# One conditioning section per layer computed inside the output projection instead of the route stage, and four spare expert chunks requested elsewhere

**Trace summary.** The page is one execution under the profiler, slowest core; times in us unless marked ns, Lnnn a source line. Parts: engine busy times, 40 slices in busy tenths (PEclk is TensorE's granted clock), DMA queues, the critical chain, the costliest instruction groups (busy, mean ns, idle before and its releaser), DMA issues.

```text
span 1334.4 us, 22176 instructions
## 1 busy us (share of the span) xinstructions
PE 1211.1 (91%) x8966; PEld 926.1 (69%) x8966; DVE 645.5 (48%) x1503; ACT 440.0 (33%) x1049; POOL 167.2 (13%) x208
## 2 busy tenths in 40 slices
PE   5899987999999999899999879999999888889986
PEld 2787854788888967666666449875998865555652
DVE  1544786464345453422222185578767645324334
ACT  3533366533334351000010175356666610000001
POOL 1810000111010210100010221000111100000001
PEclk9899999999999999999999999999999889999998
DMA  9995145423323279999999996338664989999995
GB/s 354 315 354 172 64 140 188 148 95 95 95 95 127 96 266 418 364 404 412 415 378 386 398 253 156 117 123 278 194 187 133 361 327 418 419 416 414 385 374 190
DMA packets 131832, 351.15 MB, mean 263 GB/s; under 512 B 23054, under 2 KB 84726, under 8 KB 108561
## 3 DMA queue, kind: packets, MB, share of 16 engines
q1 hardware_dynamic: 118144, 317.69, 64.4%
q0 software_dynamic: 12304, 30.37, 6.8%
q10 hardware_dynamic: 1280, 1.66, 0.4%
HBM read 330.53 MB, written 28.86 MB: 269 GB/s over the span
## 4 chain that ended last, share of the span: by engine, by line
PE 80%; DVE 8%; DMA 4%; issue 4%; ACT 2%; POOL 1%; SPq 0%; DVEq 0%; ACTq 0%; POOLq 0%
PE banks L1030 34%; PE banks L1288 16%; PE banks L1302 8%; PE banks L1280 6%; PE banks L1211 4%; PE banks L964 3%; PE banks L1136 2%; PE banks L1151 2%; PE banks L1121 1%; DMA expert_rows<-arena,rows_u 1%; DMA ring<-in_w_in 1%; DMA ring<-in_w_mod 1%; DMA ring<-in_w_e_up 1%; DVE w_lo_r L2044 1%; DVE arena L2463 1%
## 5 line engine op out<-in xcount | busy, mean ns | idle before, releaser
L2044 DVE TENSOR_TENSOR w_lo_r<-ring,w_hi_r 128x256 fp32r<-128x256 f32 x480 | 223.0, 475 | 229.5 <-ACT w_hi_r L1643 228.3
L1643 ACT ACTIVATE w_hi_r<-ring 128x256 fp32r<-128x256 f32 x480 | 197.5, 416 | 302.7 <-PE banks L1030 255.3
L1288 PE MATMUL banks<-ring,arena 128*64 128x256 f32 x2016 | 230.9, 381 | 28.1 <-issue 14.1
L1030 PE MATMUL banks<-h_hi_r,w_hi_r 128*128 128x512 f32 (+1 forms) x640 | 221.0, 345 | 6.7 <-DVE h_lo_r L1990 6.5
L1288 PEld LDWEIGHTS banks<-ring,arena 128*64 128x64 f32 x2016 | 162.0, 137 | 86.6 <-issue 36.7
L1030 PE MATMUL banks<-h_lo_r,w_hi_r 128*128 128x512 f32 (+1 forms) x640 | 219.2, 343 | 0.0
L1030 PE MATMUL banks<-h_hi_r,w_lo_r 128*128 128x512 f32 (+1 forms) x640 | 219.1, 342 | 0.0
L1030 PEld LDWEIGHTS banks<-h_hi_r,w_hi_r 128*128 128x128 f32 x640 | 121.7, 190 | 23.7 <-ACT arena L1613 5.0
L1030 PEld LDWEIGHTS banks<-h_lo_r,w_hi_r 128*128 128x128 f32 x640 | 121.8, 190 | 13.8
L1030 PEld LDWEIGHTS banks<-h_hi_r,w_lo_r 128*128 128x128 f32 x640 | 121.6, 190 | 13.9
L1302 PE MATMUL banks<-ring,att 128*64 128x512 f32 x424 | 118.2, 601 | 13.9 <-DVE att L2448 7.4
(11 more groups left out here) (274 smaller groups left out, 1714.6 us busy)
## 6 DMA issues: line engine op xcount, KB each, us to landing
ring<-in_w_e_gate SPq DMA_DIRECT2D x64, 1024.0 KB, 9.7
ring<-in_w_e_up SPq DMA_DIRECT2D x62, 1024.0 KB, 9.0
ring<-in_w_e_down SPq DMA_DIRECT2D x53, 1024.0 KB, 11.4
ring<-in_w_mod SPq DMA_DIRECT2D x48, 1024.0 KB, 5.8
ring<-in_w_in SPq DMA_DIRECT2D x38, 1024.0 KB, 8.1
expert_rows<-att POOLq DMA_DIRECT2D x23, 512.0 KB, 20.3
ring<-in_w_o SPq DMA_DIRECT2D x8, 1024.0 KB, 5.2
ring<-in_w_branch SPq DMA_DIRECT2D x8, 640.0 KB, 4.6
```

Of the source, the lines that this page charges most:

```text
L1030: ins = mm(out_ap, a, b, start=k == 0 and p_ == 0, stop=k == KD - 1 and p_ == 2)
L1288: ins = mm(banks[e * CAP:(e + 1) * CAP, bank, 0:DE], x[:, k, e * CAP:(e + 1) * CAP], w[:, k * DE:(k + 1) * DE], start=k == 0, stop=k == KD ...
L1643: fn(w_hi[:, u % AHEAD, :, :], chunk(key)[:, q * KU:(q + 1) * KU, :], ACT.Copy).then_inc(w_hi_ready, 1)
L2044: v.tensor_tensor(w_lo[:, u % AHEAD, :, :], chunk(key)[:, q * KU:(q + 1) * KU, :], w_hi[:, u % AHEAD, :, :].bitcast(F32), ALU.subtract).th ...
```

**Timings so far.**

- median of 3 runs: 1338.72 us (1332.54 to 1340.43)
- span of the profiled execution, first to last instruction: 1334.4 us
- PE busy: 1211.1 us, 91% of the span
- DVE, ACT, POOL busy: 48%, 33%, 13%
- PE's share of the chain that ended last: 80%
- moved by DMA: 351 MB, mean 263 GB/s

**Task.**

```python
def reference(...):
    for l in range(2):
        mod = (silu_c @ w_mod[l] + b_mod[l])[:, None, :]         # latent tokens
        modc = silu_cc @ w_mod[l] + b_mod[l]                      # context tokens
        sh_a, sc_a, gt_a, sh_f, sc_f, gt_f = jnp.split(mod, 6, axis=-1)
        h = modln(x, g_attn[l], sh_a, sc_a)                       # and the same for context
        y, yc = token_mixers(h, hc, ...)                          # ends with  m @ w_o
        x = x + gt_a * y
        h2 = modln(x, g_ffn[l], sh_f, sc_f)
        yt = hier_moe(h2, ...)      # router, then 32 experts of 3 matrices of 1 MiB each
        x = x + gt_f * yt
    return rmsnorm(x, g_final)      # layer 1 has only the 256 latent tokens from the mixers' output on
```

**Modification.** In each layer one section moves from the route stage into the first chunk of the output projection: (1, 1) in layer 0 and (1, 5) in layer 1. Its four chunks stand in the stream right behind chunk 0 of the projection. PE computes it after the sixth of that chunk's eight units, in bank 4, and DVE takes it out after it has split the first four units of chunk 1. In layer 0, what is left, (1, 0), is spread over the route stage: two quarters before the third tile is turned, one before `ranks`, one after the fourth tile. Four spare chunks get another place in SP's queue: in layer 0 the up of expert 25 (before chunk 1 of the projection) and spare 2 (before the last two chunks of (1, 0)), both from after the first expert gates; in layer 1 the up of expert 25 (before chunk 1) and spares 2 and 5 (after the input projection), all from after chunk 3 of the projection. (Spare 0 moves with the up of expert 25.)

```diff
-MOD_ROUTE = [[(0, 5), (1, 1), (1, 0)], [(1, 5)]]
+MOD_WO = [(1, 1), (1, 5)]
+MOD_ROUTE = [(0, 5), (1, 0)]
...
-        out += [("wo", l, c) for c in range(4)]
-        out += [("mod", k, 4 * sec + j) for k, sec in MOD_ROUTE[l] for j in range(4)]
+        out += [("wo", l, 0)] + [("mod", 1, 4 * MOD_WO[l][1] + j) for j in range(4)]
+        out += [("wo", l, c) for c in (1, 2, 3)]
+        if l == 0:
+            out += [("mod", k, 4 * sec + j) for k, sec in MOD_ROUTE for j in range(4)]
...
-        ROUTE_BANK = {(0, 5): 7, (1, 1): 7, (1, 0): 6, (1, 5): 7}
+        ROUTE_BANK = {(0, 5): 7, (1, 1): 4, (1, 0): 6, (1, 5): 4}
...
             def load_spare_up(l):
 
+                sp.wait_ge(branch_done, 24 * (l + 1))
...
-                    if j == AT[("wo", l, 3)] + 1:
+                    if l and j == AT[("in", 1, IN_ORDER[-1])] + 1:
+                        load_spare(1, 2)
+                        load_spare(1, 5)
+                    if j == AT[("wo", l, 1)]:
                         load_spare(l, 0)
-                        if l:
-                            load_spare(l, 2)
-                            load_spare_up(1)
-                            load_spare(1, 5)
+                        load_spare_up(l)
                     if j == AT[("wo", l, 3)] + 1 + SLOTS:
-                        for b in (1, 3, 4) if l else (1,):
+                        for b in (1, 3, 4) if l else (1, 2):
                             load_spare(l, b)
...
-                        else:
-                            load_spare(0, 2)
-                            load_spare_up(0)
...
             def out_proj(l):
 
+                def section():
+
+                    pe.wait_ge(gated, 24 * l + 18 + 3)
+                    for j2 in range(4):
+                        mod(*MOD_WO[l], j2)
+
                 for c in range(4):
...
+                        if r == ROUTE_BANK[MOD_WO[l]]:
+                            pe.wait_ge(mod_out, MOD_AT[MOD_WO[l]] + 1)
...
-                    split_units(("wo", l, c), outs, val_sides, wo_done, (m_lo_ready, 8 * l) if c == 0 else None)
+                    split_units(("wo", l, c), outs, val_sides, wo_done, (m_lo_ready, 8 * l) if c == 0 else None,
+                                section if c == 0 else None, 5)
...
-                for k, sec in MOD_ROUTE[l][1 - l:2 - l]:
-                    for j2 in range(4):
-                        mod(k, sec, j2)
+                    mod(1, 0, 0)
+                    mod(1, 0, 1)
+                    turn_rows((2,))
+                    mod(1, 0, 2)
                 ranks(l)
                 if l == 0:
-                    turn_rows((2, 3))
-                for k, sec in MOD_ROUTE[l][2 - l:]:
-                    for j2 in range(4):
-                        mod(k, sec, j2)
+                    turn_rows((3,))
+                    mod(1, 0, 3)
                 experts(l)
...
                     split_ahead(split_w, ("wo", l, c), ("wo", l, c + 1) if c < 3 else None)
+                    if c == 0:
+                        mod_add(*MOD_WO[l])
...
-                    mod_add(*MOD_ROUTE[l][1 - l])
```

More of the change, by code:

```diff
@@ L114 @@
 MOD_IN = [[(0, 2), (0, 4), (0, 3)], [(1, 2), (1, 4), (1, 3)]]
-MOD_ROUTE = [[(0, 5), (1, 1), (1, 0)], [(1, 5)]]
-MODS = [(0, 1), (0, 0)] + MOD_IN[0] + MOD_ROUTE[0] + MOD_IN[1] + MOD_ROUTE[1]
+MOD_WO = [(1, 1), (1, 5)]
+MOD_ROUTE = [(0, 5), (1, 0)]
+MODS = [(0, 1), (0, 0)] + MOD_IN[0] + [MOD_WO[0]] + MOD_ROUTE + MOD_IN[1] + [MOD_WO[1]]
 MOD_AT = {key: n for n, key in enumerate(MODS)}
@@ L766, in _ @@
                     j += 1
-                    if j == AT[("wo", l, 3)] + 1:
+                    if l and j == AT[("in", 1, IN_ORDER[-1])] + 1:
+                        load_spare(1, 2)
+                        load_spare(1, 5)
+                    if j == AT[("wo", l, 1)]:
                         load_spare(l, 0)
-                        if l:
-                            load_spare(l, 2)
-                            load_spare_up(1)
-                            load_spare(1, 5)
+                        load_spare_up(l)
                     if j == AT[("wo", l, 3)] + 1 + SLOTS:
-                        for b in (1, 3, 4) if l else (1,):
+                        for b in (1, 3, 4) if l else (1, 2):
                             load_spare(l, b)
[L776 to L779, removed]
-                        else:
-                            load_spare(0, 2)
-                            load_spare_up(0)
+                    if l and j == AT[("eg", 1, 3)] + 1:
+                        load_spare(1, 7)
+                        load_spare(1, 6)
                     if j == AT[("in", 0, 2)]:
@@ L1016, in turn_xn, with split_units @@
                         ins.then_inc(h_turned, 1)
-            def split_units(key, outs, sides, done, rows=None, halfway=None):
+            def split_units(key, outs, sides, done, rows=None, halfway=None, pause=UNITS // 2):
                 for q in range(UNITS):
@@ L1034, in split_units @@
                         ins.then_inc(unit_done, 1)
-                    if halfway and q == UNITS // 2:
+                    if halfway and q == pause:
                         halfway()
@@ L1343, in first_x @@
                     for k in (0, 1, 2, 3, 4, 5, 7, 6):
-                        for key in MOD_ROUTE[l][1 - l:]:
-                            if tt == 0 and k == ROUTE_BANK[key]:
-                                pe.wait_ge(mod_out, MOD_AT[key] + 1)
+                        if l == 0 and tt == 0 and k == ROUTE_BANK[(1, 0)]:
+                            pe.wait_ge(mod_out, MOD_AT[(1, 0)] + 1)
                         mm(banks[:, k, 0:SEQ], th_hi[:, tt, k * P:(k + 1) * P], picked[:, tt, :], start=tt == 0, stop=False)
@@ L2625, in _ @@
                 if l == 0:
-                    mod_add(*MOD_ROUTE[0][2])
+                    mod_add(1, 0)
                     rest_rows(0, range(4))
```

**Estimate beforehand.** PE was taken as the clock outside the experts, with transfers and PE close together inside them. Layer 0's +2.5 us and layer 1's +3.7 made +6.2, moving the median from 1338.72 to 1344.9 us, range 1336 to 1351.

**Outcome.** The edit hardly moved the run time (+0.41%).

The changed kernel takes 1343.99 us in the median (13 runs, 1340.16 to 1347.74) against 1339.6 us for the kernel before, run beside it (13 runs). The ratio is 1.0041, with a 95% interval of 1.0027 to 1.0055: slower by 4.4 us between the medians and 5.5 by the ratio (3.6 to 7.4), clear of zero and less than the 1% that the prediction took for the least that can be told. The profiled execution spans 1341.3 us, 6.9 more than the one before.

The account below looks back on a forecast made before the run.

Parts of the forecast that it names:

- Section in the projection: First projection chunk, both layers: the section stands behind PE's wait, so its whole length is added, +3.7 us each.
- Bank 4: Layer 0, start of projection chunk 1: PE waits for DVE to take the section out of the bank, +1.4 us.
- Chunk 1 behind the spares: Layer 1's projection: chunk 1, requested later, lands by about 1039, before its fourth split is wanted by about 1043: nothing.
- the cover: Layer 1's projection: the section's 3.7 us delay PE enough to hide chunk 1's lateness; without it PE waits.
- Layer 0's route: Layer 0's route stage: `first_x` starts earlier but waits at its eighth matmul for DVE, -0.95 us.
- Layer 1's route: Layer 1's route stage: 0.7 us freed, set against low clock in ranks and start of `first_x`: 0.
- rival 2: Layer 1: the low clock lasts through `first_x` into the first gate product, +4.9 us, 1349.8; chance 11%.
- The spares: Layer 0's experts: without 2 MiB queued ahead, the up product of pair 1 no longer waits, -1.56 us; layer 1 nothing.
- rival 1: Experts' stage: transfers set the pace from the first request, -10 us per layer at most, 1319 to 1325; chance 3%.
- rival 5: Both layers' experts are bound by a rate, so PE's work moves but not the end: 0, 1338.7; chance 8%.
- Rival 4: Section overlaps its neighbours, experts' stream absorbs layer 0, layer 1 gains 0.7: +2 to +3 us, 1341; chance 20%.
- rival 3: Layer 1: the low clock holds through two expert pairs, adding 14 us or more, 1358; chance 3%.

Follow-up runs that it names:

- 1: `after` with the section placed after the fourth unit of the first projection chunk instead of the sixth: 1340.01 us, 1.001 of the kernel before.
- 12: The kernel of 6 with the section back behind the sixth unit: 1345.81 us, 1.0036 of the kernel before.
- 3: The kernel before with only the new places of the spares, section not moved: 1341.59 us, 1.001 of the kernel before.
- `after`: The changed kernel with all the edits of the change, against the kernel before: 1343.99 us, ratio 1.0041.
- 4: `after` with the spares back at their old places, so only the section moves: 1346.38 us, 1.005 of the kernel before.
- 11: The kernel before with only layer 0's up of expert 25 requested behind projection chunk 3 and spare 2 later still: 1339.39 us, 0.9997 of before.
- 6: `after` with section after fourth unit, DVE's bank step before chunk 1's first split, spare 0 and expert 25's up behind chunk 3: 1334.24 us, 0.9961 of before.
- 5: `after` with one matmul per chunk instead of 8 in the moved section, loads and waits kept: 1344.65 us, 1.0026 of the kernel before.
- 9: As 8, but 17 and 9 useless matmuls instead of 30 and 14: 1333.43 us, 0.9964 of the kernel before.
- 10: As 9, plus three and four useless matmuls in layer 0's route stage: 1333.58 us, 0.9965 of the kernel before.
- 8: 6 with DVE taking (1, 0) out behind the first tile's selection, plus 30 and 14 useless matmuls in layer 1's route stage: 1335.45 us, 0.9975 of before.

**Why the prediction came out right.**

The measured +4.4 us (medians), +5.5 (ratio) and +6.9 (one span each) stand beside +6.2. The range of 1336 to 1351 held the kernel before too, so the time alone says little; the steps do, counted by the table:

- **Section in the projection.** Right in mechanism: it does not fill the wait, since it stands two units behind what ends it (experiments 1 and 12). Layer 0 has 3.66, as forecast. Layer 1 was mis-sized: 4.2 and not 3.7, inside the bounds, because the low clock lasted into it (5.09 us). I had reasoned that what the section loses at half clock its neighbours win back; they won back 0.9 of its 1.4 us.
- **Bank 4.** Forecast 1.4, measured 1.30.
- **Chunk 1 behind the spares.** "Nothing" held only by what the prediction called the cover. Its landing was mis-sized: forecast about 1039 on the scale of before, measured 1044.4, which is 1041.6 on that scale. I had counted 3 MiB at 395 GB/s, but from 1034 to 1044 DMA moved 291 to 414 GB/s, mean 354, and chunk 2 was requested before chunk 1 had landed. The section's own lateness hid it; with the section moved up (1) or missing (3) it costs 2.6 to 2.8 us of idle time.
- **Layer 0's route.** Forecast -0.95, measured -1.7 to the hinge. The waits are as described (1.15 for ACT, 1.02 at the eighth matmul). The 0.7 us too little are a term that the sum left out: the wait inside (0, 5), 0.95 us before and 0.26 after. The two quarters began where I had put them (488.1 on the scale of before) and ran at the full clock, 1.93 us and not 3.0, because the low clock fell on the 16 turns ahead of them (3.61 us, 2.52 before); what it cost was the same 1.7 us in both. In other kernels the way from the projection's end to the hinge went from 41.7 to 45.9 us; the kernel of 1, whose 16 turns took 1.97, stood at 41.8 against 43.4 in `after`.
- **Layer 1's route.** Forecast 0, measured -0.1. The clock did fall, `first_x` took 5.95 us against 5.55 in the earlier trace rows, and the first gate product ran at the full clock, so rival 2 did not come.
- **The spares.** Forecast -1.56, measured -1.8 at its place. Here a step failed: "Its cost before is the wait of 1.56 us" gave the wait to the spares alone, where moving the section takes it away as well (4), and the sum carried the gain to the end, which 11 can't confirm.
- **Not foreseen:** +1.0 between layer 0's experts and layer 1, by the clock. The profiled execution of the kernel before had a mean granted clock of 0.983, where nearly all of its other runs had 0.973 to 0.982, so a part of the 6.9 us of the spans is likely no effect of the change.
- **Luck:** the total is nearer than the terms. Layer 0 came out at +1.8 against +2.5 and layer 1 at +4.1 against +3.7; with the +1.0 that no term foresaw they make 6.9.

Rivals 1 and 5 (transfers or another rate set the pace) fall: the kernels of 6 and 12 differ only in where PE's section stands, and lie 5 us to either side of the kernel before. By the ratios these two differ by 10 us. Rival 4 (section overlaps) falls by 5. Rivals 2 and 3 (the low clock reaches the gate product, or two pairs) fall by the blocks of 7.13 us behind layer 1's `first_x`.

Layer 1's idle 4.14 and 2.27 us were followed by ranks and a `first_x` at the low level, and 9 and 10 show that activity alone, of no use to the result, keeps the full clock there (0.50 against 1.00 in the stretches above). It did not reach the first gate product in any kernel: in layer 1 that began with 7.13 us for gate and up every time. The trace agrees in this with the rule that was weighed, in the Trainium skill, TensorE: Matmul & The Clock Gate, "What's actually happening": the clock is throttled unless activity releases it. That the low level would last into the gate product was my reading of the rule, with `first_x` in front of it as activity, and it did not come out.

**What to carry to other kernels.**

Work that is to fill an engine's wait must stand ahead of the instruction that waits: two units too late, this section cost 4 us per layer, at the right place nothing. An idle time of PE can cost more than its length: in this chunk of layer 0 2.3 us were idle and 1.6 more were lost at the half clock behind them, in every kernel that had the wait. It need not: ahead of the combine group 3.02 us of idle time were followed by the full clock. So price both, and look at the rows of the place itself. When a step moves, its exit from the bank and the transfers beside it move too, and a chunk that lands late behind one cover appears as a wait when the cover is mended.

**What the hardware showed that was not expected.**

- One fp32 matmul of 256 columns on a single group of 32 output columns took 0.48 us, and four on different groups took 0.46 us together (5). Leaving three of four out saved nothing.
- A 128 x 128 fp32 matmul took 0.232 us, in two records of 0.116 (8).
- The same code came once with a low clock and once without: a block of 34 records took 5.46 us in one kernel and 4.06 in another (9 and 10), and the combine group 1.96 or 3.75 us. The longer idle time was not always the one with the low clock behind it: 3.02, 3.09 and 3.30 us ahead of that group were followed by 1.96 us (before, 1 and 5), 2.21 us by 3.21 (`after`). Executions of one kernel spread over up to 15 us, and 12 timed runs leave an interval of about 0.2% to either side.
